# A reversed table of relative positions instead of a permuting product, and small opening transfers on two queues

## The edit

The loaded table's windows are taken from a table whose last axis the host has reversed, so that the columns of `bias_t` come out in reverse order and no permutation of rows is needed; the mask is reversed likewise; and the addition to the scores reads `bias_t` with a step of -1. TensorE's permuting product, its two semaphore waits and its banks go. At the opening, 8 of the 15 later pieces of rows stay on ScalarE's queue and 7 go to GpSimd's; tokens are turned ahead of the later tiles of rows. In the first norm, one reduction moves from before the fifth to before the seventh channel tile, and two splits of weights change places with quad work.

```diff
-    parts["turn"] = (row[:, None] // 64 * 64 + 63 - row[:, None] % 64 == row[None, :]).astype(float)
-    parts["m_near"] = np.where(ok, 3.0e38, NEG)
+    parts["m_near"] = np.where(ok, 3.0e38, NEG)[:, ::-1]
...
+    late_pieces = [piece for piece in row_pieces if piece[1] > 0]
+    ACT_PIECES = 8
...
-        for p0, tile, n, ap in row_pieces:
-            if tile > 0:
-                act.dma_start(rows_in[p0:p0 + n, tile, :], ap).then_inc(s_rows, 16)
+        for p0, tile, n, ap in late_pieces[:ACT_PIECES]:
+            act.dma_start(rows_in[p0:p0 + n, tile, :], ap).then_inc(s_rows, 16)
...
         def dve_tokens():
+            for q in range(8):
+                tb, h = q // 2, q % 2
+                dve.wait_ge(init_t, q + 2)
+                dve.tensor_copy(X[:, 4 * h:4 * h + 4, tb * P:tb * P + P], bank[q % 4].rearrange("p (f t) -> p f t", t=P)) \
+                   .then_inc(init_copy, 1)
             for tile in range(1, n_row_tiles):
                 dve_vectors(tile)
-            for q in range(8):
...
             for k in range(KD):
                 if k == 4:
                     quad_to_rows(2)
+                if k == 6:
                     quad_sums(2, FIRST_QUADS[2])
...
+            first_split(0)
             quad_to_rows(3)
-            first_split(0)
+            first_split(1)
             quad_sums(3, FIRST_QUADS[3])
...
             ins.then_inc(mod_ready, 1)
-            first_split(1)
...
+        def mirrored(a):
+
+            return bass.AP(tensor=a.tensor, offset=a.offset + a.shape[-1] - 1, ap=[list(x) for x in a.ap[:-1]] + [[-1, a.shape[-1]]])
+
         def dve_bias(at_, j):
             near = table("m_near").unsqueeze(1).to_broadcast([P, 8, 64])
-            flat = bias_t[:, :, :, :].rearrange("p h r k -> p (h r) k")
-            dve.wait_ge(bias_pe, at_["bias0"] + j + 1)
-            dve.tensor_tensor(flat[:, 8 * j:8 * j + 8, :], bank[BIAS_BANKS[j % 3]].rearrange("p (r k) -> p r k", k=64), near,
-                              ALU.min).then_inc(bias_done, 1)
+            part = bias_t[:, :, :, :].rearrange("p h r k -> p (h r) k")[:, 8 * j:8 * j + 8, :]
+            if j == 0:
+                dve.wait_ge(s_tables, 16)
+                dve.wait_ge(s_bias, 16 * 16 * (at_["layer"] + 1))
+            dve.tensor_tensor(part, part, near, ALU.min).then_inc(bias_done, 1)
...
-                dve.tensor_tensor(score2[:, :, 0:S], score2[:, :, 0:S],
-                                  bias_t[:, 2 * pair:2 * pair + 2, rr:rr + 4, :].rearrange("p h r k -> p h (r k)"),
+                dve.tensor_tensor(score2[:, :, 0:S].rearrange("p e (r k) -> p e r k", k=64),
+                                  score2[:, :, 0:S].rearrange("p e (r k) -> p e r k", k=64),
+                                  mirrored(bias_t[:, 2 * pair:2 * pair + 2, rr:rr + 4, :]),
                                   ALU.add).then_inc(mask_done, 1)
...
+        for p0, tile, n, ap in late_pieces[ACT_PIECES:]:
+            pool.dma_start(rows_in[p0:p0 + n, tile, :], ap).then_inc(s_rows_late, 16)
...
         def pe_tokens():
-            pe.wait_ge(s_rows, 16 * (len(row_pieces) - first_pieces))
-            for tile in range(1, n_row_tiles):
-                pe_vectors(tile)
             for q in range(8):
...
-            pe.wait_ge(init_copy, n_row_tiles + KD)
+            pe.wait_ge(s_rows, 16 * ACT_PIECES)
+            pe.wait_ge(s_rows_late, 16 * (len(late_pieces) - ACT_PIECES))
+            for tile in range(1, n_row_tiles):
+                pe_vectors(tile)
...
-        def pe_bias(at_, j):
-            if j == 0:
-                pe.wait_ge(s_tables, 16)
-                pe.wait_ge(s_bias, 16 * 16 * (at_["layer"] + 1))
-                pe.wait_ge(acc_free, at_["fill"].start)
-            if j >= 3:
-                pe.wait_ge(bias_done, at_["bias0"] + j - 2)
-            flat = bias_t[:, :, :, :].rearrange("p h r k -> p (h r k)")
-            pe.matmul(bank[BIAS_BANKS[j % 3]][:, :], table("turn"), flat[:, 512 * j:512 * j + 512], start=True, stop=True) \
-              .then_inc(bias_pe, 1)
...
         def pe_turn(at_, j):
-            if at_["block"] == 1:
-                pe.wait_ge(bias_done, at_["bias0"] + 6)
...
-        arrays[name] = _np.ascontiguousarray(inputs[name])
+        a = inputs[name][..., ::-1] if name == "rpb" else inputs[name]
+        arrays[name] = _np.ascontiguousarray(a)
```

More of the change, by code:

```diff
@@ L269, in build_program @@
     score2, turn2 = psum[:, 4:6, :], psum[:, 6:8, :]
-    BIAS_BANKS = (3, 6, 7)
     def sem(name):
@@ L281, in build_program @@
     s_rows = sem("s_rows")
+    s_rows_late = sem("s_rows_late")
     s_tok = [sem(f"s_tok{tb}") for tb in range(4)]
@@ L333, in build_program @@
     bias_done = sem("bias_done")
-    bias_pe = sem("bias_pe")
     mix_pe = sem("mix_pe")
@@ L1302, in dve_vectors @@
         def dve_vectors(tile):
-            dve.wait_ge(init_t, tile + 1)
+            dve.wait_ge(init_t, tile + 9 if tile else 1)
             used = min(P, n_rows - tile * P)
-            dve.tensor_copy(vecs[:, tile * P:tile * P + used], bank[4 + tile % 2][:, 0:used]).then_inc(init_copy, 1)
+            dve.tensor_copy(vecs[:, tile * P:tile * P + used], bank[6 + tile % 2][:, 0:used]).then_inc(init_copy, 1)
         def dve_tokens():
+            for q in range(8):
[3 more added lines that the diff above has]
+                   .then_inc(init_copy, 1)
             for tile in range(1, n_row_tiles):
                 dve_vectors(tile)
-            for q in range(8):
[L1311 to L1314, removed]
         dve_vectors(0)
         def dve_gains():
-            dve.wait_ge(init_copy, n_row_tiles)
+            dve.wait_ge(init_copy, n_row_tiles + 8)
             dve.tensor_tensor(gain2[:, :], vec("final_g", 0, KD), vec("norm_mix", 0, KD), ALU.mult).then_inc(gain_done, 1)
@@ L2086, in pe_vectors @@
             if tile >= 2:
-                pe.wait_ge(init_copy, tile - 1)
-            pe.transpose(bank[4 + tile % 2][:, 0:used], rows_in[0:used, tile, :], ident[0:used, 0:used]).then_inc(init_t, 1)
+                pe.wait_ge(init_copy, tile + 7 if tile > 2 else 1)
+            pe.transpose(bank[6 + tile % 2][:, 0:used], rows_in[0:used, tile, :], ident[0:used, 0:used]).then_inc(init_t, 1)
         def pe_tokens():
-            pe.wait_ge(s_rows, 16 * (len(row_pieces) - first_pieces))
-            for tile in range(1, n_row_tiles):
-                pe_vectors(tile)
             for q in range(8):
@@ L2097, in pe_tokens @@
                 if q >= 4:
-                    pe.wait_ge(init_copy, n_row_tiles + q - 3)
+                    pe.wait_ge(init_copy, q - 2)
                 for f in range(4):
@@ L2140, in pe_quads @@
             pe.wait_ge(c_ready, 1)
-            pe.wait_ge(init_copy, n_row_tiles)
+            pe.wait_ge(init_copy, n_row_tiles + 8)
             for q in range(START_QUADS):
@@ L2639, in pe_attend @@
                     pe_unit(at_, *arg)
-                elif what == "bias":
-                    pe_bias(at_, arg)
                 elif what == "turn_v":
```

## The program it belongs to

```python
# block 1, per layer and head, scores of a query with the keys of its window
s_loc = q . k_window * scale + rpb[head, key_row - query_row + 7, k - q + 15]   # table 15 x 31
# keys outside the 16 columns around the query take no part
s = concat([s_loc, q . k_ctx * scale]); p = softmax(s); o = p @ [v_window, v_ctx]
# modulation of the first norm, from small products with w_mod
m = silu(c) @ w_mod[l] + b_mod[l]
h = rmsnorm(x) * norm_g * (1 + m.scale) + m.shift
```

## Where the time went without the edit

| | us |
|---|---|
| median of 3 runs | 2654.72 |
| the profiled execution, its own time | 2655.22 |
| its span | 2653.3 |
| PE busy | 2592.1 (98%) |
| VectorE busy | 1817.5 (68%) |
| ScalarE busy | 1123.9 (42%) |
| tokens' four transfers: issued | 2.3 to 3.7 |
| tokens' four transfers: from issue to landing | 4.2 to 6.9 |
| first large product (L2328) starts | 46.23 |
| mean DMA rate in the stretches 5 to 35 us, in steps of 5 | 376 to 410 GB/s |

### Profiler output for the unedited kernel

One profiled execution on the slowest core, in us unless ns is written; L12 is line 12 of the kernel. 1 busy time (PEld: TensorE's weight loads), 2 busy tenths in 40 slices (PEclk: granted clock), 3 DMA queues, 4 the chain that ended last, 5 costly groups with the idle time before them and its releaser, 6 DMA issues.

```text
span 2653.3 us, 44114 instructions
## 1 busy us (share of the span) xinstructions
PE 2592.1 (98%) x16790; PEld 2311.4 (87%) x16790; DVE 1817.5 (68%) x2599; ACT 1123.9 (42%) x1747; POOL 374.5 (14%) x352
## 2 busy tenths in 40 slices
PE   6999999999999999999999999999999999999998
PEld 4888889779888889888887899988999998899998
DVE  4888876566868578677455655675677777657876
ACT  3222233344222234222243544555656565565655
POOL 2101011042101011000020300210021121002111
PEclk8999999999999999999999999999999999999999
DMA  8565643124545445455332456544566654355664
GB/s 276 183 191 190 190 145 113 57 62 139 165 147 164 145 133 161 141 167 164 89 96 80 128 171 184 167 131 118 153 184 176 183 172 141 110 164 176 180 183 121
DMA packets 654241, 400.61 MB, mean 151 GB/s; under 512 B 11978, under 2 KB 615034, under 8 KB 653946
## 3 DMA queue, kind: packets, MB, share of 16 engines
q1 hardware_dynamic: 651232, 394.21, 49.1%
q0 software_dynamic: 1824, 3.29, 0.7%
q10 hardware_dynamic: 1018, 0.80, 0.1%
HBM read 397.21 MB, written 1.05 MB: 150 GB/s over the span
## 4 chain that ended last, share of the span: by engine, by line
PE 87%; DVE 7%; ACT 3%; issue 2%; ACTq 0%; DMA 0%; POOL 0%; DVEq 0%; POOLq 0%
PE psum L2362 18%; PE psum L2364 18%; PE psum L2363 18%; PE psum L2484 4%; PE psum L2485 4%; PE psum L2486 4%; PE psum L2160 3%; PE psum L2162 2%; PE psum L2161 2%; DVE w_lo L1298 2%; PE psum L2328 2%; PE psum L2329 2%; PE psum L2330 2%; PE psum L2590 1%; PE psum L2547 1%
## 5 line engine op out<-in xcount | busy, mean ns | idle before, releaser
L1298 DVE TENSOR_TENSOR w_lo<-raw,w_hi 128x1024 fp32r<-128x1024 f32 x609 | 767.1, 1260 | 364.8 <-ACT w_hi L920 361.0
L920 ACT ACTIVATE w_hi<-raw 128x1024 fp32r<-128x1024 f32 x609 | 639.4, 1053 | 411.0 <-PE psum L2364 259.0
L2362 PE MATMUL psum<-H_hi,w_hi 128*128 128x256 f32 (+1 forms) x2128 | 715.9, 336 | 6.5 <-issue 2.5
L2364 PE MATMUL psum<-H_lo,w_hi 128*128 128x256 f32 (+1 forms) x2128 | 712.8, 335 | 0.0
L2363 PE MATMUL psum<-H_hi,w_lo 128*128 128x256 f32 (+1 forms) x2128 | 712.5, 335 | 0.0
L2362 PEld LDWEIGHTS psum<-H_hi,w_hi 128*128 128x128 f32 x2128 | 404.1, 190 | 48.4 <-POOL H_lo L2060 3.0
L2364 PEld LDWEIGHTS psum<-H_lo,w_hi 128*128 128x128 f32 x2128 | 404.0, 190 | 40.8
L2363 PEld LDWEIGHTS psum<-H_hi,w_lo 128*128 128x128 f32 x2128 | 404.2, 190 | 39.8
L1351 DVE SCALAR_TENSOR_TENSOR quad_acc<-quad_ring,c_pad,quad_acc 128x512 f32<-128x512 f32 x448 | 359.8, 861 | 0.0
L2000 POOL TENSOR_TENSOR G_lo<-g,G_hi 128x512 f32 (+3 forms) x132 | 155.2, 1175 | 1374.6 <-ACT G_hi L1047 1080.8
L2484 PE MATMUL psum<-H_hi,w_hi 128*128 128x256 f32 (+1 forms) x960 | 300.3, 313 | 2.4 <-ACT U L1197 2.4
(11 more groups left out here) (261 smaller groups left out, 4020.4 us busy)
## 6 DMA issues: line engine op xcount, KB each, us to landing
raw<-ffn_w_in SPq DMA_DIRECT2D x176, 512.0 KB, 4.7
raw<-w_in SPq DMA_DIRECT2D x148, 512.0 KB, 3.9
quad_ring<-w_mod SPq DMA_DIRECT2D x66, 1024.0 KB, 5.2
raw<-w_up SPq DMA_DIRECT2D x88, 512.0 KB, 3.9
raw<-ffn_w_out SPq DMA_DIRECT2D x64, 512.0 KB, 4.4
raw<-w_out SPq DMA_DIRECT2D x32, 512.0 KB, 3.5
raw<-w_down SPq DMA_DIRECT2D x32, 512.0 KB, 3.7
raw<-ffn_w_out SPq DMA_DIRECT2D x32, 384.0 KB, 3.2
```

The source lines that it names most:

```text
L920: act.activation(w_hi[:, slot, :], raw[:, slot, :], ACT.Copy).then_inc(hi_done, 1)
L1298: dve.tensor_tensor(w_lo[:, slot, :], raw[:, slot, :], w_hi[:, slot, :].bitcast(F32), ALU.subtract).then_inc(lo_done, 1)
L2362: pe.matmul(o, wh, xh[:, k, 0:width], start=k == 0, stop=False)
L2364: ins = pe.matmul(o, wh, xl[:, k, 0:width], start=False, stop=k == kk - 1)
```

## Measured

About level: a run takes 0.45% less time than it did.

The changed kernel takes 2644.17 us (median of 5 runs, 2640.78 to 2645.18) against 2654.91 us (5 runs) before: a ratio of 0.9955, 95% interval 0.9944 to 0.9966. So it is 10.7 us faster; the forecast was 16.1 us.

What follows compares the result with a forecast made beforehand. PE, busy 98% of the span, was taken as the bound, with transfers limiting the opening's end. Attention 9.4 us plus opening 6.7 us made together 16 us: 2638.6 us, between 2634 and 2645, with a chance of 0.94 for faster.

Steps and rivals of the forecast that it cites:

- 9.4 and 6.7 us: Forecast gains of block 1's attention without its twelve permuting products (9.4 us) and of the opening (6.7 us).
- Layer 1's attention, forecast 5.4 us: Layer 1 has no context jobs on VectorE ahead of the scores, so should give nearly its 5.4 us.
- Layer 0's attention, forecast 4.1 us: Layer 0's first masked scores can't come 5.35 us earlier, as VectorE's idle time is short; 4.1 us counted.
- about 1 us more in smaller gaps: Layer 0's attention: VectorE idle time counted beside the 3.12 us before the first masked addition.
- The addition that reads with a step of -1, forecast to stay at 0.70 us: Attention: the masked addition with a descending read was expected to stay at 0.70 us.
- The strongest way to a slower kernel: Descending read: 16 additions at 2.8 us instead of 0.70 add 34 us, giving 2672 us; slower by any way: 0.03.
- The opening, forecast 6.7 us: First product starts near 39.5 us instead of 46.23, with tokens first and half the rows on another queue: 6.7 us.
- some 7 us earlier: Opening: with tokens first and half the rows on another queue, the root's spread can start this much earlier.
- at a rate near 400 GB/s that isn't changed: Opening: transfers take over; the second piece of weights, behind the ring's 2 MB, was there only at 34.68 us.
- Its terms (34.68, 1, 1.2 and 2 us): Opening: second weights' arrival, their rounding, their split, then the fourth quad's turn and first H; start near 39.5 us.

## Afterwards

### Why the gain was a third smaller than forecast, though direction and range held

The main cause of the measured 10.7 us is work and waits taken from TensorE in two places, the twelve permuting products of the attention and the standing for small rows at the opening, and they add up: with the permuting products gone and nothing else changed the kernel took 2647.96 us against 2654.78, 6.8 us less (interval 4.0 to 9.3), and with the new opening alone 2650.93 us, 3.9 us less (1.6 to 6.6). Both were forecast larger, 9.4 and 6.7 us, just above these intervals.

**Layer 1's attention, forecast 5.4 us: right.** The lead grew from 4.49 us at the last copy to `U` (1414.60 against 1410.11 us) to 9.68 us at the first masked addition (1427.42 against 1417.74): 5.2 us. There are no context jobs, VectorE did its six minimum operations early, in two groups with one split between them, and then waited 2.20 us for TensorE. Two rows of the chain of waits before (start us, us, what), then VectorE's timeline after:

```profile
1414.60 0.70 DVE U L1612
...
1427.42 0.71 DVE psum L1801
```

```profile
1410.71 1.89 DVE L1768 TENSOR_TENSOR bias_t<-bias_t,const 128x512 f32<-128x512 f32 x3
...
1417.74 0.70 DVE L1806 TENSOR_TENSOR psum<-psum,bias_t 128x512 f32<-128x512 f32 x1 [2.20 <-PE psum L2544]
```

**Layer 0's attention, forecast 4.1 us: the mis-sized term.** The forecast counted VectorE's 3.12 us of idle time before the first masked addition, and about 1 us in smaller gaps. The mechanism was named, that VectorE would become the limit; the size failed in two steps. The 3.12 us for which VectorE had idled before the addition were nearly all there was (3.34 us earlier, measured from the last copy to `U`): the "about 1 us more in smaller gaps" did not come, as VectorE's next split of weights waits for ScalarE, which rounds them after the exponentials: it began 6.11 us after the last copy to `U` in both kernels. And the forecast ended at the addition. Behind it TensorE now had its fill work done sooner and stood 2.25 us for the copy of `vt`; the windows show what followed (start:end, us, busy time of PE, PEld, DVE, ACT, POOL, then granted clock, DMA share, GB/s), after the change:

```profile
483.00:487.00 4.00, 1.91 (x10) 1.02 (x12) 1.91 (x5) 0.49 (x2) 0.00 (x0) 0.79 0.45 133
487.00:491.00 4.00, 4.00 (x14) 2.12 (x15) 2.05 (x3) 0.09 (x1) 0.00 (x0) 0.78 0.00 0
```

and in the kernel without the permuting products and with the old opening:

```profile
483.00:487.00 4.00, 1.76 (x14) 0.85 (x12) 2.76 (x5) 1.35 (x2) 0.00 (x0) 1.00 0.40 119
487.00:491.00 4.00, 4.00 (x19) 2.70 (x19) 2.68 (x4) 0.87 (x3) 0.00 (x0) 1.00 0.05 14
```

In the first the granted clock fell from 2.4 to 1.2 GHz for part of both stretches and 1.6 us were lost (3.34 us of lead down to 1.71 once the next scores were done), in the second, after the same idle time, it did not. In a third kernel, the changed one with all small pieces on ScalarE's queue, it fell again after 2.25 us (0.90 and 0.67). The Trainium skill, "TensorE: Matmul & The Clock Gate", section "What's actually happening", says that the monitor that sets the clock runs freely and doesn't start with the kernel, so that the moment of a change depends on where the work falls; the first two traces agree with that, with 2.25 and 2.24 us of idle time and two outcomes. That VectorE's place in the order was the cause is shown by the kernel that does layer 0's minimum operations earlier: the addition came 1.86 us sooner, TensorE idled for 0.39 us and kept its full clock, and the time was 2640.88 us in one set of runs and 2641.30 us in another, against 2644.17 us.

**The addition that reads with a step of -1, forecast to stay at 0.70 us: right.** The 16 of them have a median of 0.70 us, as with ascending reads. The strongest way to a slower kernel, 2.8 us for each, has no ground.

**The opening, forecast 6.7 us: the direction right, the size wrong.** The forecast was that tokens first would bring the root some 7 us earlier; it came as 5.1 us (the spread at 17.98 instead of 23.12 us). TensorE waited for the context's tokens until 10.7 and 12.7 us, but that isn't all: with all pieces on ScalarE's queue it turned the tokens without such waits, and the root was spread only at 17.46 us. The forecast then let the first large product start near 39.5 us, after the second piece of weights, with transfers "at a rate near 400 GB/s that isn't changed". Its terms (34.68, 1, 1.2 and 2 us) add up to 38.9 us, not 39.5. The step that failed is the unchanged rate. With half of the small pieces on GpSimd's queue the rate fell to 369 and 331 GB/s between 5 and 10 and 10 and 15 us, from 405 and 397, and the second piece of weights came at 37.49 us, not at the 34.68 us on which the forecast rested; the modulation's fourth quad of weights, awaited until 36.00 us, then set the start in this execution. In the four traces with all pieces on ScalarE's queue the second piece was rounded from 34.68 to 34.99 us, in the four with two queues from 35.85 to 37.49 us. These are windows of both kernels, first before, then after:

```profile
5.00:10.00 5.00, 0.45 (x1) 0.18 (x1) 0.29 (x1) 1.90 (x4) 0.00 (x0) 1.00 1.02 405
10.00:15.00 5.00, 1.76 (x6) 0.98 (x7) 1.05 (x5) 4.72 (x9) 0.00 (x0) 1.00 1.06 397
```

```profile
5.00:10.00 5.00, 3.65 (x16) 3.14 (x16) 1.94 (x3) 4.40 (x9) 0.86 (x2) 1.00 1.12 369
10.00:15.00 5.00, 4.29 (x20) 3.41 (x18) 3.32 (x6) 2.60 (x5) 0.00 (x0) 1.00 0.93 331
```

With all pieces on ScalarE's queue the rates are 402 and 393 GB/s again, and TensorE no longer waits between the halves of that quad. Even then the start was 40.08 us and not 39.5: the chain of waits before it is nearly all VectorE's own work from 29.75 us on, which the forecast, with transfers as the limit, left out. The Trainium skill, "DMA: Bandwidth & Descriptors", section "Issuing engines are not separate DMA queues", says that transfers issued by any engine share the same 16 DMA engines; the trace agrees, with SyncE's queue down from 1.38 to 1.09 MB between 8 and 12 us. But the slower weights are no part of the shortfall that the times show: with the minimum operations early, the kernel took 2641.30 us with two queues and 2641.47 us with one. A part that the forecast left out is the clock: the first large product started 3.79 us earlier, and 1.04 us of it was gone at the last copy to `U`, as the products ran at half clock until 48.3 us, some 5.9 us, where before it was 3.8 us. Another is the base. The start at 46.23 us was taken from one execution in which TensorE's clock had fallen in the opening; another execution with the same opening, that without the permuting products, started at 43.83 us, with a granted clock of 1.00 instead of 0.78 between 20 and 25 us and the spread's two products in 1.10 us instead of 2.04:

```profile
43.83 0.76 PE L2331 MATMUL psum<-H_hi,w_hi 128*128 128x512 f32 x1 [2.87 <-DVE H_lo L1410]
```

At the last copy to `U` ahead of layer 0's attention the two traces with the old opening stood at 469.94 and 468.05 us, the four with the new opening on two queues between 464.17 and 467.19 us. How much of the gap between 6.7 us and the measured 3.9 us is the clock's, the base's and VectorE's isn't settled: one trace of each kernel does not tell it.

### What to carry to other kernels

Taking TensorE's work out of a stage is worth its full time only until the next engine in the stage's order is the limit: follow the in-order engine through the stage, place its preparatory work in an earlier gap, and look at what TensorE does in the time it has won, as an idle time can cost more than itself by the clock (1.6 us in the trace of the changed kernel). A start read from one trace is a draw: look at the granted clock in that stretch, and at a second execution, before taking it as the base of a sum. Moving small transfers to another queue doesn't move them to other DMA engines; see what they do to the large transfers beside them. And a transfer that lands earlier is worth nothing where another engine's work ends as late.

### What the runs showed of the hardware

- GpSimd's queue spends far more DMA engine time on a small packet than ScalarE's: 130 packets of 0.06 MB in all took 26.6% of 16 engines over 4 us (0.13 us each), 450 packets of 0.19 MB 16.7% (0.024 us each), both between 8 and 12 us. In the four traces with two queues GpSimd's packets took 0.13 to 0.22 us each.
- VectorE reads an fp32 operand in SBUF with an innermost step of -1 as fast as ascending: the addition of 128x512 to PSUM took 0.70 us either way.
- After 2.25 us of idle time TensorE's granted clock fell in one trace (0.79 and 0.78 over the two stretches of 4 us), after 2.25 us it fell in another (0.90 and 0.67), and after 2.24 us it stayed at 1.00 in a third. The five executions of the changed kernel spread over 4.4 us (2640.78 to 2645.18), the nine with the idle time down to 0.39 us over 1.8 us; but nine of the kernel before, which also idles 0.39 us there, spread over 5.4 us (2653.07 to 2658.42), so that the idle time makes the spread is not shown.
